# Reordering the tail of the cross-attention in a hybrid decoder kernel: one TensorE unit ahead of a score block, later places for two short steps, and two moves in VectorE's queue

**Profile.** One profiled execution on the slowest core, in us unless ns is written; L12 is line 12 of the kernel. 1 busy time (PEld: TensorE's weight loads), 2 busy tenths in 40 slices (PEclk: granted clock), 3 DMA queues, 4 the chain that ended last, 5 costly groups with the idle time before them and its releaser, 6 DMA issues.

```text
span 3190.3 us, 46169 instructions
## 1 busy us (share of the span) xinstructions
PE 3094.0 (97%) x17454; PEld 2520.7 (79%) x17454; DVE 1908.4 (60%) x3049; ACT 1187.8 (37%) x2283; POOL 165.2 (5%) x270
## 2 busy tenths in 40 slices
PE   7999999999999999999999999999999999999997
PEld 5687797777888888877788788879777788888885
DVE  6276637437466666657655566644633756667656
ACT  3335545235233233334211366644423523333322
POOL 0008400000000000000000011200000000000000
PEclk9999999999999999999999999999999999999998
DMA  3110231001211111211222222113100211111122
GB/s 123 33 47 27 93 119 53 27 27 53 99 53 46 53 53 43 102 53 66 96 95 95 94 64 62 56 56 117 40 27 30 83 67 53 53 53 53 48 97 73
DMA packets 81320, 205.99 MB, mean 65 GB/s; under 512 B 6304, under 2 KB 39344, under 8 KB 80176
## 3 DMA queue, kind: packets, MB, share of 16 engines
q1 hardware_dynamic: 40320, 141.91, 13.7%
q10 hardware_dynamic: 40880, 62.41, 5.4%
HBM read 174.93 MB, written 29.36 MB: 64 GB/s over the span
## 4 chain that ended last, share of the span: by engine, by line
PE 86%; DVE 7%; ACT 3%; issue 2%; DMA 1%; ACTq 0%; DVEq 0%; SPq 0%
PE ps L2468 41%; PE ps L2484 14%; PE ps L2721 5%; PE ps L2719 5%; PE ps L2720 5%; PE ps L2882 2%; PE ps L2620 2%; PE ps L2600 2%; PE ps L2816 1%; DVE work L1464 1%; DMA wraw<-wstream_dram 1%; DVE hres L1495 1%; PE ps L3014 1%; PE ps L2887 1%; PE ps L2776 1%
## 5 line engine op out<-in xcount | busy, mean ns | idle before, releaser
L2468 PE MATMUL ps<-act,whi 128*128 128x512 f32 x3664 | 1154.7, 396 | 18.3 <-DVE wlo L1448 12.5
L2468 PEld LDWEIGHTS ps<-act,whi 128*128 128x128 f32 x3664 | 687.8, 189 | 180.9 <-DVE wlo L1448 14.8
L2468 PE MATMUL ps<-act,wlo 128*128 128x512 f32 x1832 | 718.8, 392 | 0.0
L1448 DVE TENSOR_TENSOR wlo<-wraw,whi 128x1024 fp32r<-128x1024 f32 x257 | 314.1, 1223 | 322.1 <-ACT whi L681 319.1
L681 ACT ACTIVATE whi<-wraw 128x1024 fp32r<-128x1024 f32 x214 | 225.3, 1056 | 592.5 <-DMA wraw<-wstream_dram 589.1
L2468 PEld LDWEIGHTS ps<-act,wlo 128*128 128x128 f32 x1832 | 345.2, 188 | 76.2
L2484 PE MATMUL ps<-act,whi 128*128 128x512 f32 x1376 | 374.3, 394 | 7.4 <-DVE work L1986 4.3
L2484 PEld LDWEIGHTS ps<-act,whi 128*128 128x128 f32 x1376 | 261.2, 190 | 66.3 <-issue 10.3
L1870 DVE TENSOR_TENSOR work<-work,ps 128x512 f32<-128x512 f32 x336 | 225.1, 685 | 103.8 <-PE ps L2721 103.7
L2484 PE MATMUL ps<-act,wlo 128*128 128x512 f32 x688 | 215.1, 394 | 0.0
L2468 PE MATMUL ps<-hid,whi 128*128 128x512 f32 x512 | 160.2, 394 | 3.5 <-DVE work L1737 2.3
(11 more groups left out here) (333 smaller groups left out, 4839.3 us busy)
## 6 DMA issues: line engine op xcount, KB each, us to landing
wraw<-wstream_dram SPq DMA_DIRECT2D x262, 512.0 KB, 3.6
qkvz<-work ACTq DMA_DIRECT2D x32, 512.0 KB, 2.7
work<-qkvz ACTq DMA_DIRECT2D x64, 256.0 KB, 3.2
hsave<-hres ACTq DMA_DIRECT2D x2, 4096.0 KB, 12.1
hres<-hsave ACTq DMA_DIRECT2D x2, 4096.0 KB, 12.6
hres<-xT_dram ACTq DMA_DIRECT2D x8, 512.0 KB, 12.4
hres<-xT_dram ACTq DMA_DIRECT2D x1, 4096.0 KB, 13.7
outT_dram<-hres SPq DMA_DIRECT2D x16, 256.0 KB, 2.0
```

Of the source, the lines that this page charges most:

```text
L1448: TT(wlo[s][:], wraw[s][:], whi[s][:].bitcast(F32), ALU.subtract).then_inc(w_split, 1)
L2468: last = mm(out_of(u)[:, 0:width], (wlo if hl else whi)[s][:, at:at + P], rhs(kt, xp, e), start=kt == hl == xp == 0, stop=kt == kts - 1 an ...
```

**Timings so far.**

| what | before |
|---|---|
| median of 3 executions (lowest to highest) | 3191.83 us (3187.67 to 3192.13) |
| the profiled execution: its time, its span | 3192.13 us, 3190.3 us |
| TensorE matmul busy | 3094.0 us, 97% of the span |
| VectorE, ScalarE busy | 1908.4 us (60%), 1187.8 us (37%) |
| chain that ended last: TensorE, VectorE, ScalarE, DMA | 86%, 7%, 3%, 1% |
| longest wait of TensorE on any one low part (L1448), and all of them | 7.6 us, 12.5 us in 5 times |
| granted clock, layer 1, 2375.8 to 2377.7 us (TensorE idle), then to 2381.4, then to 2390 | 1.00, 0.54, 1.00 |
| granted clock, layer 0, 632.8 to 634.7 us (TensorE idle), then to 638.6 | 1.00, 1.00 |

**Task.**

```python
def mem_cross_attn(h, mem_n, w_q, w_kv, w_o):
    q = (h @ w_q).reshape(B, T, XA_HEADS, XA_DH).astype(F32)
    kv = mem_n @ w_kv
    k = kv[..., :D_MODEL].reshape(B, M, XA_HEADS, XA_DH).astype(F32)
    v = kv[..., D_MODEL:].reshape(B, M, XA_HEADS, XA_DH).astype(F32)
    s = jnp.einsum('bthd,bmhd->bhtm', q, k) * (XA_DH ** -0.5)
    p = jax.nn.softmax(s, axis=-1)
    o = jnp.einsum('bhtm,bmhd->bthd', p, v).reshape(B, T, D_MODEL).astype(h.dtype)
    return o @ w_o

def reference(...):
    for i in range(DEPTH):
        ...
        c = mem_cross_attn(rms_norm(h, xa_pre_g[i]), rms_norm(mem, xa_mem_g[i]), xa_w_q[i], xa_w_kv[i], xa_w_o[i])
        h = h + rms_norm(c, xa_post_g[i])
        ...
```

**Modification.** On VectorE the call `splits(u + 14)` ahead of `maxima(5)` is gone, so the same split is made at the start of `query(14)`, behind `maxima(5)`. `result_lo(6)` stands ahead of `normalise(7)` and no longer behind it. On TensorE the unit `n + 3` goes ahead of `two(6)` (the weighted sum of block 6 and the scores of block 7), and in the next pair of units the transposes of block 7 come after step kt = 1 (before: 0), its weighted sum after kt = 4 (before: 2). No arithmetic is added or removed, and every part is made once per layer.

```diff
@@ VectorE, attention @@
                 output(4)
-                splits(u + 14)
                 maxima(5)
                 query(14)
                 query(15)
@@
                 output(6)
                 maxima(7)
+                result_lo(6)
                 normalise(7)
-                result_lo(6)
                 add_square(0, False)
                 output(7)
                 result_lo(7)
@@ TensorE, attention @@
                 units([(n + k, ux + k) for k in range(3)], 0, ready=lambda kt: (act_ready, stage + kt // 2 + 1),
                       after={1: lambda: p_transposes(5), 3: lambda: two(5), 6: lambda: p_transposes(6)})
+                units([(n + 3, ux + 3)], 0)
                 two(6)
-                units([(n + 3, ux + 3)], 0)
                 for k in (0, 2):
                     units([(n + k, ux + 4 + k), (n + k + 1, ux + 5 + k)], 1,
                           ready=lambda kt: (act_ready, stage + 4 + kt // 2 + 1),
-                          after=None if k else {0: lambda: p_transposes(7), 2: lambda: weighted(7)})
+                          after=None if k else {1: lambda: p_transposes(7), 4: lambda: weighted(7)})
```

**Effect.** New time over old: 1.0088, so slower.

The changed kernel takes 3218.68 us (median of 4 executions, 3215.97 to 3219.85) against 3191.54 us before (4 executions, 3187.67 to 3192.13). The ratio is 1.0088, with a 95% interval of 1.0074 to 1.0102: slower, by about 27 us. The forecast was 3210 us, 3203 to 3216.

What follows compares the result with a forecast made beforehand. TensorE was taken to bound the stretch; waits of 7.7 us per layer, 15.5 us for two, plus 2.5 us for the slower clock, on 3191.54 us before, gave 3210 us, range 3203 to 3216.

Steps and rivals of the forecast that it cites:

- TensorE bounds the stretch: From the last query units to the attention's end in either layer, TensorE nearly alone in the chain; no work added.
- The later split: At the split TensorE waits for, behind maxima(5): the wait ends about 1.1 us later per layer.
- The transposes of block 7: Between block 7's scores and transposes: 12 matmuls (2.75 us) cover about 7.05 us, so TensorE idles about 4.3 us.
- Step kt = 6: Low part of block 7 ready 3.65 us after its weighted sum, 6 matmuls (1.37 us) between: 2.3 us idle.
- The sum of the waits: New or longer TensorE waits in the changed stretch: 7.7 us per layer, 15.5 us for two.
- The clock: Slow matmuls after six new or longer waits over both layers: 1 to 6 us more, 2.5 taken.
- The strongest way to a faster kernel: Third weight block's 1.86 us wait goes, block 7's stay covered: about 3186 us; chance of faster 0.02.

**Why the direction and the waits were right and the time too low.**

**The main cause.** Unit n + 3, 24 matmuls of 5.5 us, was moved ahead of the scores of block 7 and no longer covers the softmax that follows them; that leaves TensorE idle for 4.28 us in each layer, and at half clock behind it. With this unit alone put back, the changed kernel takes 3202.0 instead of 3218.7 us (12.1 instead of 27.1 us over the kernel before measured beside it), and the stretch that the change touches is 15.9 us shorter, of the 25.1 us that the change added there. The unit doesn't act alone: VectorE's swap, the low part of block 6 made ahead of the normalising, makes up half of these 4.28 us. With both of VectorE's moves undone and TensorE's part of the change kept, the stretch was 13.5 us shorter. The two savings are together more than 25.1 us: they overlap, and neither edit is the whole cause. The rest is the weighted sum of block 7 moved from kt = 2 to kt = 4 (2.33 us idle per layer) and the split made 1.1 us later.

**That TensorE bounds the stretch, and the sum is one of waits and clock: right.** Its 17454 matmuls are the same; it idled 14.2 us more in the stretch, and over the whole kernel its busy time grew by 11.3 us. VectorE did the same work in 1907.5 us against 1908.4 and ScalarE in 1188.3 against 1187.8.

**The later split, forecast as 1.1 us per layer: right.** In layer 0 the third weight block's first matmul starts 7.99 us after the scores of block 5 begin, where it was 6.87 us before. As idle time only 0.4 us of it is seen there (2.26 against 1.86 us), as matmuls at the lower clock fill the rest. The removed call had run in idle time of VectorE, ahead of scores that weren't ready; behind `maxima` the same split stands in the row that TensorE waits for. With this edit alone the kernel took 3192.9 us, 1.0007 of before with an interval that holds 1.

**The transposes of block 7, forecast as 4.3 us idle: right, 4.28 us in both layers.** 7.05 us pass between the scores and the normalised probabilities, and 12 matmuls cover 2.75 of them; in the order of TensorE's queue 6 of these 12 are there because the transposes come one step later. Two edits share the wait. With `normalise(7)` put first again, all else of the change kept, the wait was 2.21 us and the kernel took 3209.7 us. The same swap made alone in the kernel before cost nothing that can be measured (3191.4 us, ratio 1.0000, 0.9991 to 1.0010), since there 6.96 us of matmuls covered 7.05 us.

**Step kt = 6, forecast as 2.3 us idle: right, 2.33 us.** The chain from the weighted sum through `output` and the high part to the low part takes 3.7 us in either kernel (the forecast's own rows give 3.68 us where it wrote 3.65); 6 matmuls stand before it where 18 did.

**The sum of the waits, 15.5 us for two layers: right.** 1.1, 4.28 and 2.33 us make 7.7 us per layer, 15.4 us for two.

**The clock, forecast as 1 to 6 us with 2.5 taken: wrong, and this is the term that put the time outside the range.** It was 25.1 - 15.5 = 9.6 us in the stretch; with 9.6 in place of 2.5 the forecast's sum is 3216.9 us, past its upper end of 3216. The last 1.8 us up to the measured 3218.7 aren't accounted for: the medians differ by 27.1 us, the stretch by 25.1 us in the profiled executions. The granted clock shows the same: about 6.1 us lost per layer, at 0.60, 0.50 and 0.60 behind the three waits, against 0 and 1.7 us in the layers before. Filling the waits with matmuls that nobody reads kept the clock at 1.00 throughout and took 10.0 us out of the stretch, although every useful step was held up as long as in the changed kernel (3209.5 us in all, 19.7 us over before). The forecast had one example of each outcome, 1.86 us idle followed by full clock in layer 0 and by 0.54 in layer 1, and took about 0.4 us for each of six waits. By that pair alone an average wait of 1.86 us cost 0.9 us, and the new waits are longer: 4.28 us idle cost about 2.7 us both times. In hindsight, with 1.7 us for each of the four shorter ones and 2.7 us for the two long ones, less the 1.7 us already paid, the sum would have been 10.5 us and the time about 3218 us.

The Trainium skill, "TensorE: Matmul & The Clock Gate", Part 1, "The HAM clock gate", has the two levels, 1.2 and 2.4 GHz, and says that how many matmuls run at the lower one at the start of a kernel varies from run to run. The profiles agree with the levels (stretches at 0.50 and at 1.00 of 2.4 GHz). They show a like variation in the middle of a kernel: a wait of 1.86 us in the kernel before was followed by 1.00 in one layer and by 0.54 in the other.

**The range was too narrow for that.** A term that one wait pays with nothing and the next with 1.7 us, six times over, has an upper end of 10 us and more. The forecast put it at 6 us at most, and even 3216 us, the high end of its range, leaves 8.7 us for it beside the 15.5 us of waits.

**The strongest way to a faster kernel didn't come.** No wait shrank. Undoing the unit's move left the wait for the split and the one at kt = 6, and still took 1.004 of before.

What stays open: why the clock stayed full after some idle times of about 2 us and fell after others of the same length. With TensorE's part of the change alone it stayed at 1.00 behind both waits of 2.2 us and fell behind both of 2.3 us; with the unit put back into the changed kernel it fell behind one of the two waits of 2.33 us and stayed full behind the other; with the swap undone in the changed kernel it fell behind all six. So the length of the wait alone doesn't decide it. Three parts weren't run by themselves: the unit's move, the new place of the transposes, and that of the weighted sum.

**What to carry to other kernels.**

Between a producer on TensorE and the step that consumes what the other engines make of it, add up the matmuls that stand in program order and compare them with the latency of the chain: what isn't covered is idle, to a tenth of a microsecond, and an edit to one queue can cost nothing (0.0 us) or its full latency (2.1 us per layer, and more with the clock) by what another queue has as cover. A new idle time of TensorE of 2 to 4 us is to be priced with the slow stretch behind it, here another 0 to 3.4 us each, about two thirds of the idle time again over the whole change. The Trainium skill, "Perfetto Trace Analysis", under "Optimization Strategies", asks for the other engines to be tuned so that matmuls keep going; here the cheaper way would be the order alone, as the unit put back shows (27.1 us over before became 12.1).

**What the runs showed of the hardware.**

Of waits of the same place and length, some were followed by full clock and some not: 1.86 us idle ahead of the third weight block gave 1.00 and 0.54 in the two layers of one execution. In the seven kernels without extra matmuls the changed stretch has 26 waits of 1.86 to 2.34 us (the short second wait for a split counted with the first), and the lower level came behind 18 of them: 1 of 2 in the kernel before, 4 of 4 in the changed one, 2 of 4 with the unit put back, 2 of 6 with TensorE's part alone, 2 of 2 with the split removed alone, 1 of 2 with the swap alone, 6 of 6 with the swap undone. Behind 4.28 us idle the clock was at 0.50 for the next 4 us in both layers, and matmuls of 512 columns started 0.43 us apart there instead of 0.23. TensorE's busy time grew by 11.3 us with no instruction more, so a busy share of 97% before and after hid it entirely; the granted clock of short stretches showed it.
